# Two transformer blocks on one core: matmuls on zeros at the start, the FFN norm and its first unit by token halves, and a chunk-ordered copy of the residual

## The chip, the core and the metric

The kernel runs on one core of a Trainium2 chip. Its engines work side by side and wait for each other on semaphores: TensorE (PE in the profile, its weight loads PEld), VectorE (DVE), ScalarE (ACT), GpSimd (POOL), and SyncE (SP), which here issues nearly all DMA transfers, in program order. The metric is the device time of one execution in microseconds, the median of three runs. All data are fp32.

## The reference

256 tokens of width 1024 go through two blocks; cut to what matters here:

```
# first block
h = x
z = rms_norm(h, attn_norm) @ w_in                 # q, kv, gates, linear-attention parts
h = h + concat(o_nsa, o_gla) @ w_out
u = causal_dwconv(rms_norm(h, ffn_norm) @ w_up)   # w_up: 1024 x 5632
gate, up = split(u)
h = h + (silu(gate) * up) @ w_down
# second block
h = h + mixer_block(rmsnorm(h, norm1_g), ...)     # gated convolution, attention, w_o
# mixture of experts: 64 experts in 8 groups, 2 of the best group for each token
hf = rmsnorm(h, norm2_g)
g = argmax(hf @ w_group);  top 2 of (hf @ w_router)[g]
out[t] = h[t] + sum over its two experts e of weight * ((silu(x @ w1[e]) * (x @ w3[e])) @ w2[e])
```

## The kernel before, in words

Every engine has one program written out by hand; nothing is scheduled by a planner. SBUF holds the residual `h` (128 partitions x 2 token halves x 1024), the transposed normed rows `hT` (8 chunks of 128 features x 256 tokens) and `arena`, eleven slots of 4096 columns, 2 MiB each. Slots 4, 5, 9, 10 take the dense weights in turn; slots 0 to 2 and 6 to 8 hold activations, slot 3 constants and small parameters. PSUM has eight banks of 512 columns (`ps`).

A norm works by token halves: ACT sums squares (`squares`), DVE scales the rows into `xn` (`norm_rows`, L1457), PE turns 8 chunks of a half (`norm_turn`, L656), and DVE and ACT take them from PSUM into `hT` with the gain (`norm_take`, L1467 and L2252; L2254 for a norm taken by halves). Norm 0 is the first, ahead of w_in. Norm 1 is ahead of the FFN: PE ends the output projection (`wout`, L874), turns half 0, waits for half 1, turns it, waits for all of `hT`, and starts the FFN. The FFN has 11 units (`ffn_up`, L1019) of 32 matmuls 128x256, each unit on 2 x 128 columns of gate and of up. An fp32 matmul is two instructions in the trace, a transpose is one. A feature chunk c takes columns c, c+8, c+16, ... of the residual (the views `(n c)`), so a chunk is read at every eighth element.

The last stage is the mixture of experts, by 32 pairs of experts with 6 weight loads ("units") of 2 MiB for each pair, 192 in all, through the eleven slots of `MOE_SLOTS`. SP issues them in order, each when its slot is free (`moe_wait`). Unit 3 goes to arena slot 3; units 8 to 10 wait until the last projection `wo` has read its weights; units 11 and 12 go where units 0 and 1 were and wait for `up_half`, which PE gives when half of pair 0's up products are done.

Before the pairs comes routing. For token half 0 and then half 1: add the last projection to `h` (`add_last`, L2086), transpose (`turn_h`, L1253), router logits (L1265), top choices on DVE (L2099 to L2111, giving `assigned`), ranks on PE (L1288, L1359), slots (L2118) and one-hot selections on DVE (`choose`, L2127, giving `sel_ready`), and a gather of the rows by matmul with the selection (`gather_first`, L1307: 8 matmuls 128x128, so 16 instructions, for each half; the weights are chunks of `h`). Then pair 0: its up products (L1317), the residual put into PSUM with an identity matmul (L1387, four times 128x512), the gather for a later pair (`gather_slice`, L1300), down products (L1337), and so on.

## Time and profile before

| what | value |
|---|---|
| median of three runs | 1600.43 us (1600.11 to 1600.45) |
| the profiled execution's own time | 1606.55 us |
| its span in the profile | 1604.7 us |
| PE busy | 1296.9 us, 81% of the span |
| DVE, ACT, POOL busy | 431.8, 218.7, 13.9 us |
| bytes by DMA | 501.79 MB, mean 313 GB/s |
| mean granted TensorE clock | 0.911 of 2.4 GHz |

Busy shares are means over stages with different limits, so they are read beside the chain of work that ended last and beside short stretches. The profiled execution is 6 us longer than the median of the timed runs; places within it are given in us from its start.

### The profile page before, as it was taken

What the parts mean: (1) busy time and instruction counts of PE and PEld (TensorE: products, weight loads), DVE (VectorE), ACT (ScalarE), POOL (GpSimd) and SP (SyncE); (2) the same over time, 40 slices, a digit from 0 to 9 for tenths busy, and PEclk for the clock granted to TensorE, in tenths of its full rate; (3) what the DMA queues carried; (4) which work ended last, traced back from release to release, by engine and by line L of the source; (5) the groups of instructions that cost most, each with busy time, mean ns of one, the idle gap of its engine ahead of it and who ended that gap; (6) DMA issues with size and microseconds to landing.
All of it is one profiled execution on the core that took longest, in us unless ns stands there. A gap on an engine that the chain in (4) does not pass through costs nothing.

```text
span 1604.7 us, 15980 instructions
## 1 busy us (share of the span) xinstructions
PE 1296.9 (81%) x6657; PEld 722.4 (45%) x6657; DVE 431.8 (27%) x1017; ACT 218.7 (14%) x523; POOL 13.9 (1%) x26
## 2 busy tenths in 40 slices
PE   7999999999999999998657757657567577577576
PEld 4665688864488744554323323323223223223231
DVE  3344233384154566331110110110111111111111
ACT  3334323211022100210000000000000000000000
POOL 2000000000000000000000000000000000000000
PEclk9999999999999999999888888879879888888888
DMA  9441087412632457889999999999999999999996
GB/s 294 161 153 53 11 288 261 157 52 85 230 124 87 156 180 273 352 345 427 427 428 428 428 428 428 426 429 427 427 428 428 427 429 426 428 427 427 428 425 266
DMA packets 91393, 501.79 MB, mean 313 GB/s; under 512 B 6669, under 2 KB 34689, under 8 KB 65216
## 3 DMA queue, kind: packets, MB, share of 16 engines
q1 hardware_dynamic: 90560, 500.00, 76.8%
q0 software_dynamic: 768, 0.85, 0.4%
q8 instruction: 50, 0.82, 0.2%
q14 instruction: 15, 0.12, 0.0%
HBM read 499.78 MB, written 1.05 MB: 312 GB/s over the span
## 4 chain that ended last, share of the span: by engine, by line
PE 60%; DMA 35%; DVE 3%; ACT 1%; issue 1%; SPq 0%; ACTq 0%; DVEq 0%
DMA arena<-in_w 35%; PE ps L1317 9%; PE ps L1019 9%; PE ps L699 7%; PE ps L1193 6%; PE ps L694 5%; PE ps L1337 4%; PE ps L1300 4%; PE ps L1050 3%; PE ps L1346 2%; PE ps L874 2%; PE ps L1245 2%; DVE moe_turned L2191 1%; PE ps L1328 1%; PE ps L1090 1%
## 5 line engine op out<-in xcount | busy, mean ns | idle before, releaser
L1317 PE MATMUL ps<-arena,hT 128*32 128x512 f32 x2048 | 288.9, 727 | 255.4 <-DMA arena<-in_w 250.9
L1317 PEld LDWEIGHTS ps<-arena,hT 128*32 128x32 f32 x2048 | 80.6, 130 | 462.7 <-issue 462.7
L1019 PE MATMUL ps<-hT,arena 128*128 128x256 f32 x704 | 154.1, 382 | 1.0 <-ACT hT L2252 1.0
L2189 DVE TENSOR_TENSOR moe_hid<-moe_hid,ps 64x512 f32<-64x512 f32 x32 | 22.1, 689 | 484.4 <-ACT moe_hid L2536 484.4
L1337 PE MATMUL ps<-arena,moe_turned 128*32 128x512 f32 x1024 | 124.4, 629 | 25.1 <-DVE moe_turned L2191 25.1
L1019 PEld LDWEIGHTS ps<-hT,arena 128*128 128x128 f32 x704 | 135.1, 192 | 20.1 <-DVE hT L1467 1.3
L699 PE MATMUL ps<-hT,arena 128*128 128x256 f32 x512 | 113.9, 380 | 0.1
L2536 ACT ACTIVATE moe_hid<-ps 64x512 f32<-64x512 f32 x32 | 18.9, 589 | 679.6 <-PE ps L1317 679.6
L699 PEld LDWEIGHTS ps<-hT,arena 128*128 128x128 f32 x512 | 96.8, 190 | 15.0 <-issue 2.2
L694 PE MATMUL ps<-arena,hT 128*128 128x512 f32 x192 | 84.1, 594 | 0.0
L1193 PE MATMUL ps<-arena 128*128 128x512 f32 x176 | 77.0, 592 | 0.0
L1337 PEld LDWEIGHTS ps<-arena,moe_turned 128*32 128x32 f32 x1024 | 31.3, 114 | 93.2 <-issue 63.7
L1300 PEld LDWEIGHTS ps<-router_w,h 128*128 128x128 f32 x256 | 62.2, 334 | 11.7 <-issue 11.6
L2191 DVE COPY moe_turned<-ps 128x512 f32<-128x512 f32 x32 | 22.1, 692 | 167.0 <-PE ps L1328 167.0
L1300 PE MATMUL ps<-router_w,h 128*128 128x128 f32 x256 | 65.0, 407 | 0.0
L1346 PE MATMUL ps<-moe_y,moe_turned 64*128 64x512 f32 x256 | 63.6, 615 | 0.8 <-DVE moe_y L2193 0.8
L1300 PEld LDWEIGHTS ps<-sel_first,h 128*128 128x128 f32 x224 | 54.4, 334 | 10.6 <-issue 10.6
L2528 ACT ACTIVATE hT<-ps,gcol 128x128 f32<-128x128 f32 x124 | 35.5, 368 | 166.4 <-PE ps L1300 162.4
L1300 PE MATMUL ps<-sel_first,h 128*128 128x128 f32 x224 | 57.1, 408 | 0.0
L2193 DVE COPY moe_y<-ps 128x512 f32<-128x512 f32 x32 | 22.1, 692 | 128.3 <-PE ps L1337 128.3
L694 PEld LDWEIGHTS ps<-arena,hT 128*128 128x128 f32 x192 | 35.9, 190 | 43.5 <-issue 43.2
L1193 PEld LDWEIGHTS ps<-arena 128*128 128x128 f32 x176 | 33.3, 190 | 40.7 <-issue 38.7
(397 smaller groups left out, 1074.3 us busy)
## 6 DMA issues: line engine op xcount, KB each, us to landing
arena<-in_w SPq DMA_DIRECT2D x192, 2048.0 KB, 37.8
arena<-in_w_in SPq DMA_DIRECT2D x18, 2048.0 KB, 8.3
arena<-in_w_up SPq DMA_DIRECT2D x22, 1024.0 KB, 6.8
arena<-in_w_down SPq DMA_DIRECT2D x5, 2048.0 KB, 12.2
arena<-in_w_out SPq DMA_DIRECT2D x2, 2048.0 KB, 14.3
arena<-in_w_conv_out SPq DMA_DIRECT2D x2, 2048.0 KB, 8.5
arena<-in_w_attn_out SPq DMA_DIRECT2D x2, 2048.0 KB, 8.4
arena<-in_w_o SPq DMA_DIRECT2D x2, 2048.0 KB, 8.1
```

Source lines behind the costliest of these rows:

```text
L694: last = mm(ps[:, at, :], xT[:, c, bank * P:(bank + 1) * P], w[:, c, :], start=(c == 0), stop=(c == KC - 1))
L699: last = mm(o, w[:, c, q * P:(q + 1) * P], xT[:, c, :], start=(c == 0), stop=(c == KC - 1))
L874: last = mm(ps[:, at, :], x[:, half * P:(half + 1) * P], w[:, c, :], start=(c == 4), stop=(c == 3), skip_group_check=True)
L1019: last = mm(ps[:, 2 * s + a, g * S:(g + 1) * S], up[:, c, g, a * P:(a + 1) * P], hT[:, c, :], start=(c == 0), stop=(c == KC - 1))
L1050: return mm(ps[:, bank, :], x, w, start=(i == 0), stop=(i == NPAIR - 1))
L1193: last = mm(bank7(g, product), lhs, rhs, start=(c == 0 and product not in (2, 3)), stop=(c == 3), skip_group_check=True)
L1300: last = mm(ps[:, bank, i * P:(i + 1) * P], hview[:, half, c, :], sel[s // 2 % 2][:, half, :], start=(half == 0), stop=(half == 1))
L1317: last = mm(ps[k * CAP:(k + 1) * CAP, UP, :], x[:, c, (k % 2) * CAP:(k % 2 + 1) * CAP], w[:, at:at + DE], start=(c == 0), stop=(c == KC - 1))
L1337: last = mm(ps[k * CAP:(k + 1) * CAP, DN, :], a[:, m * 64 + (k % 2) * CAP:m * 64 + (k % 2 + 1) * CAP], w[:, at:at + 512], start=(m == 0), ...
L1346: last = mm(ps[:, 2 * half + n, :], sT[rows, half * P:(half + 1) * P], moe_y[rows, :], start=False, stop=False, skip_group_check=True)
L2191: v.tensor_copy(moe_turned[:, p % 2, :], ps[:, HT, :]).then_inc(aT_ready, 1)
L2528: last = a_(xg[s // 2 % 2][:, c, :], ps[:, bank, i * P:(i + 1) * P], ACT.Copy, scale=gcol[:, 3, c:c + 1])
```

## The change

The residual moves to a new tile `h_res` in arena slot 3 (`cmp_w2`, which was there, goes to another place); x is loaded into it, and all norms, additions and transposes use it. `h` becomes a copy of it with the columns in chunk order (chunk by chunk, 128 columns each), written by POOL in four pieces of 512 columns as `add_last` ends; the gathers read `h`. Slot 3 is thus busy until routing ends: it becomes the last of `MOE_SLOTS`, its load waits for `gathered`, and every other load of the first eleven moves up one unit. Of the four residual matmuls of pair 0, the two of half 0 move into routing; the two of half 1 stay, and read `h` in chunk order through a strided view. At the start PE multiplies zeros, four matmuls 128x512. Norm 1 is turned and taken by halves, half 0 within the last `wout`, and the first FFN unit is done in four parts by token halves (`first_up`).

```diff
-        MOE_SLOTS = [arena[:, i, :] for i in (0, 1, 2, 3, 4, 5, 6, 7, 9, 10, 8)]
+        MOE_SLOTS = [arena[:, i, :] for i in (0, 1, 2, 4, 5, 6, 7, 9, 10, 8, 3)]
...
-                sp.dma_start(h[:, half, :], t["x"][half * P:(half + 1) * P, :]).then_inc(x_in, 16)
+                sp.dma_start(h_res[:, half, :], t["x"][half * P:(half + 1) * P, :]).then_inc(x_in, 16)
...
                 if unit < 3:
                     sp.wait_ge(attn2_done, 1)
-                elif unit == 3:
-                    sp.wait_ge(merged, 1)
-                elif unit in (6, 7):
+                elif unit in (5, 6):
                     sp.wait_ge(m_turned, 4)
+                elif unit == NSLOT - 1:
+
+                    sp.wait_ge(gathered, 1)
                 elif unit < NSLOT:
-                    sp.wait_ge(dense_used, released(UNIT[{4: "wao0", 5: "wao1", 8: "wo0", 9: "wo1", 10: "wo1"}[unit]]))
+                    sp.wait_ge(dense_used, released(UNIT[{3: "wao0", 4: "wao1", 7: "wo0", 8: "wo1", 9: "wo1"}[unit]]))
...
+            for half in range(2):
+                for n in range(2):
+                    pool.wait_ge(bank_emptied_dve, emptied("D", PROD[f"wo_h{half}"], n))
+                    nc.gpsimd.tensor_copy(
+                        h[:, half, :].rearrange("p (c n) -> p n c", c=KC)[:, n * 64:(n + 1) * 64, :],
+                        h_res[:, half, n * 512:(n + 1) * 512].rearrange("p (n c) -> p n c", c=KC)).then_inc(h_moved, 1)
...
+            pe.wait_ge(zeroed, 5)
+            zeros = attT.rearrange("p a b -> p (a b)")
+            for _ in range(4):
+                mm(ps[:, 7, :], zeros[:, 0:P], zeros[:, 0:512], start=True, stop=True)
             pe.wait_ge(ident_in, 16)
...
-            wout(1, 1, False)
-            for n in range(2):
-                pe.wait_ge(bank_filled, filled(PROD["wout_h1"], n))
-                pe.sem_inc(dense_used, 1)
-            for half in range(2):
-                norm_turn(1, xn, half)
-            wait_hT(8)
...
+            wout(1, 1, False, lambda: norm_turn(1, xn, 0))
...
+            def first_up(a, half):
+
+                up = dense_at(RING_SLOT[u0]).rearrange("p (c g n) -> p c g n", c=KC, g=2)
+                for g in range(2):
+                    for c in range(KC):
+                        last = mm(ps[:, a, g * S + half * P:g * S + (half + 1) * P], up[:, c, g, a * P:(a + 1) * P],
+                                  hT[:, c, half * P:(half + 1) * P], start=(c == 0), stop=(c == KC - 1))
+                if half:
+                    last.then_inc(ff_filled, 1)
+
+            wait_hT(8)
+            first_up(0, 0)
+            for n in range(2):
+                pe.wait_ge(bank_filled, filled(PROD["wout_h1"], n))
+                pe.sem_inc(dense_used, 1)
+            norm_turn(1, xn, 1)
+            first_up(1, 0)
+            wait_hT(12)
+            first_up(0, 1)
+            first_up(1, 1)
...
-            hview = h.rearrange("p a (n c) -> p a c n", c=KC)
+            hview = h.rearrange("p a (c n) -> p a c n", c=KC)
...
             pe.wait_ge(sel_ready, 1)
+            pe.wait_ge(h_moved, 2)
             for s in range(2):
                 gather_first(s, 0)
             mm(ps[:, 7, 0:NE], ones, assign[:, 0, :], start=True, stop=False)
+            mm(ps[:, 0, :], ident, h_res[:, 0, 0:512], start=True, stop=False, skip_group_check=True)
             pe.wait_ge(assigned, 2)
...
+            mm(ps[:, 1, :], ident, h_res[:, 0, 512:1024], start=True, stop=False, skip_group_check=True)
             pe.wait_ge(sel_ready, 2)
+            pe.wait_ge(h_moved, 4)
...
-                    for half in range(2):
-                        for n in range(2):
-                            mm(ps[:, 2 * half + n, :], ident, h[:, half, n * 512:(n + 1) * 512], start=True, stop=False,
-                               skip_group_check=True)
+                    for n in range(2):
+                        rows = h[:, 1, :].rearrange("p (c n) -> p n c", c=KC)[:, n * 64:(n + 1) * 64, :]
+                        mm(ps[:, 2 + n, :], ident, rows, start=True, stop=False, skip_group_check=True)
...
             for half in range(2):
-                for n in range(2):
-                    add_rows(half, n)
+                add_rows(half, 0)
+                if half:
+                    norm_take(1, 0)
+                add_rows(half, 1)
                 dve.wait_ge(bank_emptied_dve, emptied("D", PROD[f"wout_h{half}"], 1))
                 norm_rows(1, xn, half)
-            norm_take(1)
+            norm_take(1, 1)
```

The order of PE's instructions shows where three of these stand. First, around norm 1, before (moving operand first, then the weights; 128x512 and so on is the output):

```order
L814 MATMUL ps<-arena 64x256 x2
L814 MATMUL ps<-arena 64x128 x2
L819 MATMUL ps<-arena 128x256
L874 MATMUL ps<-arena 128x512 x16
L656 MATMUL ps<-consts,arena 128x128 x16
L1019 MATMUL ps<-hT,arena 128x256 x32
```

and in the changed kernel, whose line numbers differ (L888 is `wout`, L666 `norm_turn`, L1044 `first_up`):

```order
L828 MATMUL ps<-arena 64x256 x2
L828 MATMUL ps<-arena 64x128 x2
L833 MATMUL ps<-arena 128x256
L888 MATMUL ps<-arena 128x512 x14
L666 MATMUL ps<-consts,arena 128x128 x8
L888 MATMUL ps<-arena 128x512 x2
L1044 MATMUL ps<-hT,arena 128x128 x16
L666 MATMUL ps<-consts,arena 128x128 x8
L1044 MATMUL ps<-hT,arena 128x128 x48
```

The 16 transposes are split in two groups of 8, the first two matmuls ahead of the end of `wout`, the second behind a quarter of the FFN's first unit, whose 32 matmuls of 256 columns are 64 of 128.

Second, at the end of routing, before, from the last rank matmuls (L1360, L1361) over the second gather (L1307) into pair 0:

```order
L1360 MATMUL ps<-moe_turned,consts 128x64
L1361 MATMUL ps<-moe_turned,consts 128x64
L1307 MATMUL ps<-sel_first,h 128x128 x8
L1317 MATMUL ps<-arena,hT 32x512 x32
L1387 MATMUL ps<-h,consts 128x512 x4
L1300 MATMUL ps<-router_w,h 128x128 x8
```

and in the changed kernel (L1390, L1395 and L1422 are the residual's matmuls, L1338 the gather, L1348 the up products):

```order
L1390 MATMUL ps<-arena,consts 128x512
L1392 MATMUL ps<-moe_turned,consts 128x64
L1393 MATMUL ps<-moe_turned,consts 128x64
L1394 MATMUL ps<-moe_turned,consts 128x64
L1395 MATMUL ps<-arena,consts 128x512
L1338 MATMUL ps<-sel_first,h 128x128 x8
L1348 MATMUL ps<-arena,hT 32x512 x32
L1422 MATMUL ps<-h,consts 128x512 x2
L1331 MATMUL ps<-router_w,h 128x128 x8
```

Two of the four residual matmuls now stand ahead of the second gather, one on each side of the rank matmuls; two stay behind pair 0's up products.

## Rows read from the trace of the kernel before

**Rows 1.** The page: span, and GB/s moved in 40 equal slices of it
```profile
span 1604.7 us, 15980 instructions
...
GB/s 294 161 153 53 11 288 261 157 52 85 230 124 87 156 180 273 352 345 427 427 428 428 428 428 428 426 429 427 427 428 428 427 429 426 428 427 427 428 425 266
```
**Rows 2.** The chain that ended last: start us, length us, what
```profile
474.24 1.75 PE ps L1155 x16
...
678.36 1.08 PE ps L1265 x8
...
681.52 4.02 PE ps L1307 x16
...
699.50 3.63 PE ps L1387 x8
...
731.87 22.01 DMA arena<-in_w
```
**Rows 3.** Stretches: us, busy by engine, granted PE clock, DMA share, GB/s
```profile
690.00:695.00 5.00, 4.05 (x32) 2.16 (x34) 3.15 (x13) 2.02 (x4) 0.00 (x0) 0.86 0.04 16
695.00:700.00 5.00, 5.00 (x46) 1.75 (x39) 2.63 (x12) 0.45 (x1) 0.00 (x0) 1.00 0.62 184
```
**Rows 4.** Timeline of SP's DMA issues: start us, length us, queue, line
```profile
678.33 1.09 SPq L568 DMA_DIRECT2D arena<-in_w  x2
...
696.11 4.26 SPq L568 DMA_DIRECT2D arena<-in_w  x4
```
**Rows 5.** Timeline around norm 1; in brackets idle before, and what ended it
```profile
162.34 14.00 PE L874 MATMUL ps<-arena 128*128 128x512 f32 x32 [0.86 <-ACT arena L2331]
...
171.65 0.75 DVE L1457 TENSOR_SCALAR arena<-h,rstd 128x1024 f32<-128x1024 f32 x1
...
178.51 0.75 DVE L1457 TENSOR_SCALAR arena<-h,rstd 128x1024 f32<-128x1024 f32 x1
...
179.32 1.97 PE L656 MATMUL ps<-consts,arena 128*128 128x128 f32 x8 [1.69 <-DVE arena L1457]
...
182.27 17.95 PE L1019 MATMUL ps<-hT,arena 128*128 128x256 f32 x73 [0.98 <-ACT hT L2252]
...
198.73 1.02 ACT L2396 ACTIVATE arena<-ps,arena 128x256 f32<-128x256 f32 x2 [3.17 <-PE ps L1019]
```
**Rows 6.** Stretches of the FFN's first unit, columns as in rows 3
```profile
184.00:186.00 2.00, 2.00 (x6) 1.55 (x6) 0.00 (x0) 0.00 (x0) 0.00 (x0) 0.50 0.00 0
186.00:188.00 2.00, 2.00 (x11) 1.70 (x10) 0.00 (x0) 0.00 (x0) 0.00 (x0) 0.94 0.00 0
```
**Rows 7.** ACT groups: line, operation, shapes, count | busy us, mean ns
```profile
L2254 ACT ACTIVATE hT<-ps,gcol 128x128 f32<-128x128 f32 x8 | 2.3, 369 | 5.9 <-PE ps L656 5.9
```
**Rows 8.** Timeline of the start
```profile
2.58 0.06 DVE L1446 MEMSET tail<- 128x1 f32 x1
...
9.28 3.39 PE L656 MATMUL ps<-consts,arena 128*128 128x128 f32 x16 [9.28 <-DVE arena L1457]
...
13.96 7.14 PE L716 MATMUL ps<-hT,arena 128*128 128x256 f32 x32 [1.29 <-DVE hT L1467]
```
**Rows 9.** Weight loads by shape: count | busy us, mean ns | idle before
```profile
L1307 PEld LDWEIGHTS ps<-sel_first,h 128*128 128x128 f32 x32 | 7.8, 334 | 1.1 <-DVE sel_first L2127 1.0
...
L850 PEld LDWEIGHTS ps<-arena 128*128 128x128 f32 x16 | 2.5, 188 | 1.4 <-issue 1.4
```
**Rows 10.** Timeline of the end of routing
```profile
678.24 0.69 DVE L2086 TENSOR_TENSOR h<-h,ps 128x512 f32<-128x512 f32 x1 [4.22 <-PE ps L1245]
...
684.42 0.23 DVE L2111 TENSOR_TENSOR moe_turned<-moe_turned 128x64 f32<-128x64 f32 x1
...
686.05 0.22 DVE L2118 SCALAR_TENSOR_TENSOR route<-ps,moe_turned 128x64 f32<-128x64 f32 x1 [1.26 <-PE ps L1359]
...
687.28 4.20 PE L1307 MATMUL ps<-sel_first,h 128*128 128x128 f32 x16 [0.89 <-DVE sel_first L2127]
...
692.42 7.07 PE L1317 MATMUL ps<-arena,hT 128*32 128x512 f32 x64 [0.94 <-DVE hT L2171]
```

More of the change, by code:

```diff
@@ L400, in norm_bank @@
         def norm_bank(k, c, half):
-            if k == 2:
-                return ps[:, 4 + 2 * half + c // 4, (c % 4) * P:(c % 4 + 1) * P]
-            bank = ((0, 1, 2, 3), (5, 6, 7, 2))[k][c // 2]
+            if k:
+                return ps[:, ((5, 6), (7, 2))[half][c // 4] if k == 1 else 4 + 2 * half + c // 4, (c % 4) * P:(c % 4 + 1) * P]
+            bank = c // 2
             return ps[:, bank, (c % 2) * S + half * P:(c % 2) * S + (half + 1) * P]
@@ L656, in norm_turn @@
                     last = turn(norm_bank(k, c, half), view[:, half, c, :], ident)
-                    if c % 4 == 3 if k == 2 else c % 2 and half:
+                    if c % 4 == 3 if k else c % 2 and half:
                         last.then_inc(xT_turned, 1)
@@ L865, in gla_turn, with wout @@
                 last.then_inc(gla_turned, 1)
-            def wout(half, n, gla):
+            def wout(half, n, gla, between=None):
                 w = slot_view(UNIT[f"wout{n}"])
@@ L875, in wout @@
                               skip_group_check=True)
+                    if between is not None and c == 2:
+                        between()
                 if not gla:
@@ L1021, in ffn_up @@
                     last.then_inc(ff_filled, 1)
-                    if a == 0 and not first:
+                    if a == 0:
                         pe.wait_ge(ff_filled, 2 * k)
@@ L1026, in _ @@
             u0 = U_FFN
-            ffn_up(0, dense_loads(u0), 0, first=True)
+            pe.wait_ge(dense_loaded[RING_SLOT[u0]], dense_loads(u0))
+            def first_up(a, half):
[16 more added lines that the diff above has]
+            first_up(1, 1)
             with nc.tensor.Fori(0, NPAIR // 2) as i:
@@ L1137, in _ @@
                         if a == "q0" and q % 2 == 0:
-                            wait_hT(12 + 2 * q)
+                            wait_hT(16 + 2 * q)
                         part(a, hT, True, q)
@@ L1252, in turn_h @@
                 for c in range(4):
-                    last = turn(ps[:, banks[c // 2], c * P:(c + 1) * P], h[:, half, (4 * n + c) * P:(4 * n + c + 1) * P], ident)
+                    last = turn(ps[:, banks[c // 2], c * P:(c + 1) * P], h_res[:, half, (4 * n + c) * P:(4 * n + c + 1) * P], ident)
                 last.then_inc(h_turned, 1)
@@ L1258, in logits @@
                 if n:
-                    pe.wait_ge(hT_dve, 17 + half)
+                    pe.wait_ge(hT_dve, 21 + half)
                 if n == half:
-                    pe.wait_ge(hT_act, 17 + 2 * half)
+                    pe.wait_ge(hT_act, 21 + 2 * half)
                 else:
-                    pe.wait_ge(hT_act, 17 + half)
+                    pe.wait_ge(hT_act, 21 + half)
                 for c in range(4 * n, 4 * n + 4):
@@ L1784, in add_rows2 @@
             def add_rows2(half, n, what):
-                o = h[:, half, n * 512:(n + 1) * 512]
+                o = h_res[:, half, n * 512:(n + 1) * 512]
                 return v.tensor_tensor(o, o, what, ALU.add)
@@ L2084, in add_last @@
                 b = filled_bank(f"wo_h{half}", n)
-                o = h[:, half, n * 512:(n + 1) * 512]
+                o = h_res[:, half, n * 512:(n + 1) * 512]
                 v.tensor_tensor(o, o, b, ALU.add).then_inc(bank_emptied_dve, 1)
@@ L2237, in squares @@
                 to = moe_y[:] if junk is None else junk[:, half, n * 512:(n + 1) * 512]
-                then(a_(to, h[:, half, n * 512:(n + 1) * 512], ACT.Square,
+                then(a_(to, h_res[:, half, n * 512:(n + 1) * 512], ACT.Square,
                         accum_out=ssq[:, half, n:n + 1]))
@@ L2386, in _ @@
                     squares(half, n, xn)
-            norm_take(1)
+                    if half and not n:
+                        norm_take(1, 0)
+            norm_take(1, 1)
             def ffn_step(k, s):
```

21 lines of the change are left out of this document (11 added, 10 removed).

## The prediction

> **What bounds the kernel now.** I read the page's rate of transfers first. From the nineteenth slice (722 us) to the last but one it stands at 425 to 429 GB/s [rows 1]: a flat top. From there the kernel ends when 192 expert loads of 2 MiB have come through, one in 4.91 us at 427 GB/s. The chain agrees: from the first rows' arrival up to 731.87 it holds PE and a little DVE and ACT, then a DMA of weights ends each pair's wait [rows 2]. So PE time after 732 us is worth nothing, and the question is when the transfers begin to run without a gap. The stretches show it: at 690 to 695 they move 16 GB/s, at 695 to 700 184 GB/s [rows 3], that is 5 x 184/427 = 2.15 us of full flow, which began at 697.85. SP's timeline shows why: the last two of the first eleven units go out at 678.33, unit 11 only at 696.11, when pair 0's first half is done [rows 4]; it flows 1.74 us after its issue. So the end is 697.85 plus bytes, and 697.85 hangs on PE's chain from the start of the kernel. Each us that PE saves ahead of 692 moves the end by a us, if nothing else holds unit 11.
>
> Below, times are those of the old trace; each step gives its own shift.
>
> **Zeros at the start.** 16 transposes take 3.39 us [rows 8], against 1.75 us for 16 at 474 us [rows 2]: the first ones run at 1.2 GHz, half of 2.4, after PE has done nothing for 9.28 us. The rows of half 1 come during them, and the first matmul waits 1.29 us for `hT` till 13.96 [rows 8]. The zeros may begin after the memsets, 2.65 us; 8 instructions of 512 columns cost 0.87 us each at half speed (twice the 14.00/32 = 0.44 of `wout` [rows 5]), so they end between 6.2 and 9.6 us. If the clock is then up, the 8 transposes of half 1 take 0.87 instead of about 1.6 us, and DVE and ACT begin some 0.4 us earlier. I take 0.4 us. Bounds: 0 (the clock stays low, and transposes of half 0 shifted to 9.6 still mostly end before half 1 comes) and 0.7 (the whole difference).
>
> **Norm 1 and the first unit.** Before: `wout` ends at 162.34 + 14.00 = 176.34; half 0's transposes; PE waits 1.69 us for the rows of half 1, written at 178.51 + 0.75; transposes 1.97 us; 0.98 us for `hT`; the first unit begins at 182.27, and ACT takes its second part at 198.73 [rows 5], so PE ended it at about 198.65. That is 16.4 us, because the clock stands at 0.50 until 186 and is full again only then [rows 6]: after the wait PE runs at 1.2 GHz.
>
> After: half 0's rows are there at 172.40 [rows 5], so the 8 transposes stand in `wout` without a wait and lengthen it by 8 x 0.109 (1.75/16 [rows 2]) = 0.87, to 177.21. They start after half of the last `wout`, at 174.6, and end at 175.5; ACT then needs 4 x 0.369 = 1.48 us [rows 7], till about 177.0, while PE does the other two matmuls. So `wait_hT(8)` is nearly free. Then 64 matmuls 128x128 = 128 instructions. No row has this form. It is bounded by the transposes, 0.109 each, and by the router logits, 1.08/8 = 0.135 [rows 2], which load the same weights for fewer columns in a group so short that filling and draining count. I take 0.112, near the lower end, because long groups are what the first unit has. A part (32 instructions) takes 3.58 us, so the first ends at 180.8; half 1's rows, later by the 0.87 us, come at 180.13, so the other 8 transposes (0.87) wait for nothing, and the next part of 3.58 us covers DVE and ACT taking half 1. PE ends the unit at 177.21 + 0.87 + 128 x 0.112 = 192.4 instead of 198.65: 6.2 us. Bounds: 6.7 at 0.109, 3.3 at 0.135. PE has no gap in it, so no drop of the clock either; if a gap like that of 1.69 us came back, so would the slow clock behind it, which costs about 2 us (from 182.27 till past 186 at half speed). From here to routing everything hangs on PE, and the loads of that stretch wait for PE's releases, so they move with it.
>
> **The copy and the gathers.** A gather's weights, every eighth element of `h`, load in 334 ns against 188 ns for packed ones [rows 9], and a group of 16 instructions takes 4.02 us [rows 2], 0.251 each. In chunk order I price them at 0.112 again, 1.8 us (1.75 to 2.2 by the bounds above). The first group then ends at 683.3 instead of 685.5, one residual matmul (two instructions, 2 x 3.63/8 = 0.91 us [rows 2]) at 684.5, just ahead of `assigned` at 684.42 + 0.23. The rank matmul thus goes at once; before, DVE got the ranks only at 686.05, 1.4 us later [rows 10]. Two instructions at 0.135 and as much again for two handovers make 0.55, so selections and second gather come 0.85 us earlier, at 686.43; the other residual matmul fits between. The gather saves another 2.4, and pair 0 begins at 692.42 - 3.25 = 689.17. Unit 11 is released 696.11 - 692.42 = 3.69 later, at 692.86, and could flow at 694.6.
>
> The second gather now also waits for POOL's last copy, which may start when DVE's last addition ends, 678.93 [rows 10]: it has 7.5 us. No POOL copy is in the trace. DVE takes 0.69 us for such a piece, and ten times that would still be hidden, so I cost it at nothing. [...]
>
> **The slot.** Unit 10 now waits for the first four matmuls of the second gather, issued at about 687.4. The two loads issued at 678.33 are done at 690.2 (16 GB/s is 0.2 us of flow after 690 [rows 3]), so unit 10 follows them directly, 690.2 to 695.1, and unit 11 behind it at 695.1, not 694.6. The transfers' empty stretch, which was 690.2 to 697.85, is filled by a load that earlier lay before 666. Gain: 697.85 - 695.1 = 2.75, I take 2.8 us. Bounds: 3.2, if bytes flow a little closer; -1.0, if the gathers stay at 0.251 and the residual matmuls only delay them.
>
> **The rest.** Two residual matmuls less after pair 0's up products, and 2 us less for every later gather, lie behind the transfers. The two that stay read `h` with a stride of 128 elements; at the price of the strided weights (0.251 per 128 columns) they take 4 x 1.0 instead of 4 x 0.45 us. The Trainium skill, SBUF — State Buffer, section "Door 1: The DMA port swizzle", says that consecutive reads from one 16-byte line run at full rate and each new line costs, which speaks against this view too; by the packed rate or by that one the sum is the same, since the transfers of units 11 to 14 cover it, and without them it would be 2.2 us. Moved parameters and changed counts of semaphores add no instruction.
>
> **Sum.** 0.4 + 6.2 + 2.8 = 9.4 us: of the profiled span 1604.7 [rows 1], 1595.3, and of that execution's own time 1606.55, 1597.2. The timed median lies 6.1 us below the latter; the same us come off it: 1600.4 - 9.4 = 1591.0 us.
>
> **Rivals.** (1) Small matmuls cost 0.135: the second step gives 3.3, the sum is 6.5, 1593.9 us. For it: the logits' rows; against it: the transposes. 11 in 100. (2) The transfers restart no earlier (unit 10's late release, a held DVE chain or gathers that stay slow): 0.4 + 6.2 = 6.6, 1593.8 us. For it: two conditions, release and gather, must both come before 693; against it: they clear it by only some us, but each by itself. 12 in 100. (3) Nothing moves, because the transfers are bound from earlier on: 1600.4. Against it: the empty stretch at 690. 5 in 100. (4) Slower: POOL's last copy takes the wait. The second gather could start 0.85 + 2.4 + 6.2 us after 686.43 and the kernel be as fast as before, so it decides from a copy of 17 us, 24 times DVE's 0.69; at 25 us it is 8 us slower, 1608. Nothing speaks for it but the want of a row. 4 in 100. The forecast: 66 in 100, with 1589.5 to 1592.5 as its own range; 2 in 100 for the rest.
>
> **How the numbers follow.** Lowest sum by the bounds: 0.7 + 6.7 + 3.2 = 10.6, 1589.8; I go to 1589.0, as the stretch at the low clock need not be equally long in each execution. Highest that the cases (1) and (2) give with no gain at the start: 0 + 3.3 + 0, 1597.1. Range 1589 to 1597. A measurement of this kernel can tell about 0.2%, 3.2 us, from no change, so faster means below 1597.2: the forecast, (1) and (2), 0.89; within, 0.07, with (3); slower 0.04.
>
> **What would show it.** In the new profile: the first big matmul at 13.5; the unit of 128 small instructions ending near 192, with the granted clock at 1.00 from 172 to 195; gathers of 16 instructions in 1.8 us; pair 0 at 682.6 (689.17 less 6.6); no stretch under 400 GB/s after about 674. I am wrong if the small matmuls or the strided ones hold PE where it is the bound, if POOL's copies last longer than 7 us, or if the transfers still pause after unit 9.

## The result, and the profile after

| | median of the timed runs | its runs | ratio to the kernel before |
|---|---|---|---|
| before, same comparison | 1604.59 us | 20, all but one 1600.1 to 1607.3 | |
| after | 1597.62 us | 20, 1593.5 to 1602.4 | 0.9963 [0.9951, 0.9974] |

The change makes the kernel faster by 0.37%, 5.9 us of 1604.6 (4.2 to 7.9 by the interval; the plain medians differ by 7.0). The forecast was 9.4 us and a time of 1591.0, in 1589 to 1597; the measured 1597.62 lies above that range. The sign was right, the time was not. Two things went into the miss, and the rest of the document takes them apart: the level from which 9.4 was subtracted, and 2.4 to 3.5 us of the gain. One run of before, at 1930.25 us, and one of a later experiment, at 4159.82, were in a slow state and count in no ratio.

The profiled execution of the changed kernel took 1600.05 us, its span 1598.3. First the engines' rows at the start, read on PE's timeline (start, duration, line, operation; in brackets the wait ahead and what ended it). The zeros are L721, the transposes L666, the first big group L730 (before: L716 in [rows 8]); behind it comes the unit `kv_tok` (L704, before L694).

```profile
2.73 5.97 PE L721 MATMUL ps<-arena 128*128 128x512 f32 x8 [2.73 <-DVE tail L1480]
9.22 1.13 PE L666 MATMUL ps<-consts,arena 128*128 128x128 f32 x8 [0.52 <-DVE arena L1491]
11.21 1.16 PE L666 MATMUL ps<-consts,arena 128*128 128x128 f32 x8 [0.86 <-DVE arena L1491]
```

The zeros do what they were to do: 16 transposes cost 2.3 us instead of 3.39. Then the chain of work that ended last (start, duration, work), from the first big group to pair 0:

```profile
13.69 8.83 PE ps L730 x32
...
24.94 6.88 PE ps L704 x16
...
106.50 5.27 PE ps L709 x16
...
163.83 12.29 PE ps L888 x28
176.12 0.89 PE ps L666 x8
177.00 1.72 PE ps L888 x4
178.72 3.57 PE ps L1044 x32
182.29 0.88 PE ps L666 x8
183.17 10.72 PE ps L1044 x96
193.89 124.34 PE ps L1029 x576
...
341.75 23.46 PE ps L1081 x54
...
666.98 6.88 PE ps L1276 x16
...
682.14 2.05 PE ps L1338 x16
685.12 7.07 PE ps L1348 x64
...
718.97 27.67 DMA arena<-in_w
```

Three more lines from the chain of the profile of before:

```profile
23.52 6.88 PE ps L694 x16
...
346.13 23.46 PE ps L1050 x54
...
671.34 6.88 PE ps L1245 x16
```

The first big group starts 0.27 us earlier than before, and takes 8.83 us where it took 7.14 [rows 8]. So the next unit starts at 24.94, not 23.52, and `wout` at 163.83 instead of 162.34 [rows 5]: 1.5 us lost. From `wout` on, the forecast's second step stands in the rows: the transposes and the 128 small instructions (3.57 + 10.72 us, 0.1117 each) follow each other without a gap, and the unit ends at 193.89, 30.06 us after `wout`'s start. Before it was about 198.65 - 162.34 = 36.31, its end read from ACT's row [rows 5]. The gathers take 2.05 us instead of 4.02 and 4.20 [rows 2, 10].

The granted clock (PEclk, in parts of 2.4 GHz) by stretches of the same execution says why the group is long. The columns are stretch, its length, busy time of PE, PEld, DVE, ACT, POOL with their instructions, PEclk, DMA share, GB/s:

```profile
10.00:14.00 4.00, 1.82 (x14) 1.44 (x13) 2.71 (x6) 1.99 (x6) 1.82 (x3) 1.00 1.06 253
14.00:18.00 4.00, 4.00 (x12) 3.20 (x11) 0.00 (x0) 0.89 (x1) 0.00 (x0) 0.57 0.98 263
...
100.00:106.00 6.00, 6.00 (x58) 5.06 (x58) 3.73 (x16) 1.06 (x3) 0.00 (x0) 0.74 0.01 2
...
182.00:186.00 4.00, 4.00 (x38) 4.00 (x37) 1.13 (x4) 1.14 (x4) 0.94 (x2) 1.00 0.41 86
```

After 182 us the clock is at its upper level (2.4 GHz), where it stood at 0.50 before [rows 6]. But at 14 to 18 us it is now mostly at the lower one (1.2 GHz), and around 102 us again. Last the transfers from 676 us on, same columns:

```profile
676.00:680.00 4.00, 3.92 (x28) 3.28 (x28) 3.51 (x19) 1.24 (x1) 0.00 (x0) 1.00 0.90 371
680.00:684.00 4.00, 3.91 (x25) 2.83 (x24) 2.45 (x16) 1.45 (x8) 0.00 (x0) 1.00 1.04 442
684.00:688.00 4.00, 3.06 (x30) 1.13 (x32) 3.15 (x13) 1.74 (x3) 0.00 (x0) 1.00 0.95 401
688.00:692.00 4.00, 4.00 (x40) 1.26 (x32) 2.64 (x12) 0.00 (x0) 0.00 (x0) 1.00 1.02 414
692.00:696.00 4.00, 4.00 (x12) 1.26 (x8) 0.69 (x1) 0.59 (x1) 0.00 (x0) 1.00 1.02 430
```

The empty stretch of [rows 3] is gone: from 680 us no stretch of 4 us is under 400 GB/s. The forecast had that from about 674 us on; 676 to 680 has 371. POOL's copies, the work without a row before, are four:

```profile
L646 POOL COPY h<-arena x4: 1063/1083/1092, 650.2 to 674.6; 128x512 f32<-128x512 f32 x4
```

1.08 us each; the last ends at 675.7, and the second gather starts at 682.14. These copies read packed rows and write at a stride of 128 elements; packed on both sides, in a kernel further down, one takes 0.61 us.

The mean granted clock of the whole execution fell from 0.911 to 0.884, although the kernel got faster. With strided gathers and all else of the change it is 0.917, and PE is busy for 1294 us instead of 1230: most of what packed gathers save lies behind 719 us, where PE waits for transfers anyway. A mean over the kernel says nothing of the stretches that set the time.

### The profile page after: what moved, and what is told of

It is laid out like the page before. It is cut to its first block, busy times and chain, and to the rows that moved or that the text cites. A ratio compares the mean times of both kernels' runs of the same rounds, so it can differ in the third digit from the quotient of the medians.

```text
span 1598.3 us, 16137 instructions
## 1 busy us (share of the span) xinstructions
PE 1230.1 (77%) x6729; PEld 658.9 (41%) x6729; DVE 432.5 (27%) x1021; ACT 218.9 (14%) x527; POOL 18.3 (1%) x30
## 4 chain that ended last, share of the span: by engine, by line
PE 58%; DMA 38%; DVE 3%; ACT 1%; issue 1%; SPq 0%; ACTq 0%; DVEq 0%
DMA arena<-in_w 37%; PE ps L1348 9%; PE ps L1029 8%; PE ps L709 7%; PE ps L1224 6%; PE ps L704 5%; PE ps L1368 4%; PE ps L1081 3%; PE ps L1331 2%; PE ps L1377 2%; PE ps L888 2%; PE ps L1276 2%; PE ps L1044 1%; DVE moe_turned L2227 1%; PE ps L1359 1%
## 5 line engine op out<-in xcount | busy, mean ns | idle before, releaser
L1348 PE MATMUL ps<-arena,hT 128*32 128x512 f32 x2048 | 287.8, 725 | 324.4 <-DMA arena<-in_w 320.5
L1348 PEld LDWEIGHTS ps<-arena,hT 128*32 128x32 f32 x2048 | 79.9, 131 | 531.0 <-issue 531.0
L1029 PE MATMUL ps<-hT,arena 128*128 128x256 f32 x640 | 138.3, 379 | 0.0
L1368 PE MATMUL ps<-arena,moe_turned 128*32 128x512 f32 x1024 | 117.8, 601 | 25.1 <-DVE moe_turned L2227 25.1
L1029 PEld LDWEIGHTS ps<-hT,arena 128*128 128x128 f32 x640 | 121.7, 190 | 16.3
L709 PE MATMUL ps<-hT,arena 128*128 128x256 f32 x512 | 115.6, 384 | 0.1
L709 PEld LDWEIGHTS ps<-hT,arena 128*128 128x128 f32 x512 | 98.1, 193 | 15.4 <-issue 2.3
L704 PE MATMUL ps<-arena,hT 128*128 128x512 f32 x192 | 84.1, 595 | 0.0
L1224 PE MATMUL ps<-arena 128*128 128x512 f32 x176 | 77.0, 593 | 0.0
L704 PEld LDWEIGHTS ps<-arena,hT 128*128 128x128 f32 x192 | 36.0, 190 | 43.4 <-issue 43.2
L1799 DVE SCALAR_TENSOR_TENSOR arena<-ps,arena 128x255 f32<-128x255 f32 x44 | 21.0, 478 | 83.7 <-ACT arena L2434 83.7
L1081 PE MATMUL ps<-arena 128*128 128x512 f32 x96 | 42.3, 593 | 0.0
L1377 PEld LDWEIGHTS ps<-moe_y,moe_turned 64*128 64x128 f32 x256 | 22.1, 186 | 42.7 <-issue 41.0
L1331 PEld LDWEIGHTS ps<-router_w,h 128*128 128x128 f32 x256 | 29.9, 192 | 12.7 <-issue 12.7
```

What stands on the lines that cost most here:

```text
L704: last = mm(ps[:, at, :], xT[:, c, bank * P:(bank + 1) * P], w[:, c, :], start=(c == 0), stop=(c == KC - 1))
L709: last = mm(o, w[:, c, q * P:(q + 1) * P], xT[:, c, :], start=(c == 0), stop=(c == KC - 1))
L1029: last = mm(ps[:, 2 * s + a, g * S:(g + 1) * S], up[:, c, g, a * P:(a + 1) * P], hT[:, c, :], start=(c == 0), stop=(c == KC - 1))
L1081: return mm(ps[:, bank, :], x, w, start=(i == 0), stop=(i == NPAIR - 1))
L1224: last = mm(bank7(g, product), lhs, rhs, start=(c == 0 and product not in (2, 3)), stop=(c == 3), skip_group_check=True)
L1331: last = mm(ps[:, bank, i * P:(i + 1) * P], hview[:, half, c, :], sel[s // 2 % 2][:, half, :], start=(half == 0), stop=(half == 1))
```

## The experiments

Theory 1, from the rows above: the zeros cost 1.4 us, because they raise the clock early and the pauses behind them (0.52, 0.86, 1.32 us) let it fall under the first big group. Rival: the low clock has nothing to do with the zeros and lies elsewhere in each execution. Of the next four kernels three were made for that, and one for the second step of the forecast.

**No zeros.**

```
-            pe.wait_ge(zeroed, 5)
-            zeros = attT.rearrange("p a b -> p (a b)")
-            for _ in range(4):
-                mm(ps[:, 7, :], zeros[:, 0:P], zeros[:, 0:512], start=True, stop=True)
```

> The changed kernel without its four multiplications of zeros; all else stays. Theory: the zeros are what costs 1.4 us at the start. They raise the granted clock before the rows come, and the pauses behind them (0.52, 0.86 and 1.32 us) let it fall again under the first big group. Without them the 16 transposes take 3.4 us at half speed, the first big matmul starts at 13.9 to 14.0, its 32 instructions take 7.14 us (changed kernel: 8.83) with the clock at 1.00, the first instruction of the next unit (kv_tok) starts at 23.5 instead of 24.94, and pair 0 at 683.7 instead of 685.12; the whole 1.4 us less than the changed kernel. Rival: the fall has nothing to do with the zeros (it comes and goes between executions, or follows from something else in the change): the 32 instructions still take about 8.8 us and kv_tok starts at 25 or later.

Measured: 1602.52 us, 0.9974 [0.996, 0.9988] of before. The chain:

```profile
14.04 8.83 PE ps L726 x32
...
25.28 6.88 PE ps L704 x16
```

The group takes 8.83 us without a single zero, and kv_tok (L704) starts later than with them. Theory 1 fell; what the rival says of this kernel is what came.

**Zeros through all pauses.** `fill(n, cols)` multiplies zeros n times; it stands behind the four and around the transposes.

```
+            def fill(n, cols):
+                for _ in range(n):
+                    mm(ps[:, 7, 0:cols], zeros[:, 0:P], zeros[:, 0:cols], start=True, stop=True)
...
+            fill(4, 512)
+            fill(1, 256)
             pe.wait_ge(ident_in, 16)
-            for half in range(2):
-                norm_turn(0, xn, half)
+            norm_turn(0, xn, 0)
+            fill(2, 256)
+            norm_turn(0, xn, 1)
+            fill(3, 256)
             wait_hT(4)
```

> The changed kernel with more zeros: one matmul of 256 columns behind the four, two between the transposes of half 0 and of half 1, three behind those of half 1, so that TensorE pauses nowhere before the first big group. Theory (the pauses behind the zeros let the clock fall): the clock stands at 1.00 from about 8 to 24 us, the 32 instructions of the first big group take 7.14 us, start at 13.7 to 13.9, and kv_tok starts at 23.2 to 23.4, 1.6 us before the changed kernel's 24.94 and a little before the old kernel's 23.52. Rival (having been busy early itself makes the clock fall, whatever lies between): the group still takes 8.8 us and kv_tok starts at 25.

Measured: 1593.82 us, 0.9926 [0.9912, 0.994] of before. PE's timeline of its start:

```profile
9.32 1.13 PE L666 MATMUL ps<-consts,arena 128*128 128x128 f32 x8 [0.34 <-DVE arena L1498]
10.29 1.03 PE L723 MATMUL ps<-arena 128*128 128x256 f32 x4
11.16 1.14 PE L666 MATMUL ps<-consts,arena 128*128 128x128 f32 x8
12.13 1.46 PE L723 MATMUL ps<-arena 128*128 128x256 f32 x6
13.62 7.14 PE L737 MATMUL ps<-hT,arena 128*128 128x256 f32 x32
```

No pause between the transposes and the group, and the group takes 7.14 us. The low clock near 102 is gone too, which I had not expected; the clock reads 1.00 up to 700 us. One profile can't say whether the filled pauses did it; further ones follow.

**Zeros alone, in the kernel before** (the four lines above, added to it).

> The kernel before with the four multiplications of zeros and nothing else of the change. Theory (zeros followed by pauses cost 1.4 us): the first big group starts at 13.7 but takes 8.8 us instead of 7.14, kv_tok starts at 24.9 instead of 23.52, wout at 163.8 instead of 162.34; the whole 1.4 us longer, less than its measurement can tell. The forecast's step: kv_tok at 23.1, 0.4 us earlier than before. Rival (the fall belongs to something else of the change): kv_tok at 23.1 to 23.5.

Measured: 1601.58 us, 0.9972 [0.9961, 0.9983]. kv_tok at 23.12, after a group of 7.14 us: the forecast's own step, 0.4 us. With nearly the same pauses as in the changed kernel (0.45, 0.67 and 1.32 us) the clock did not fall, so the pauses alone don't decide it.

**The first unit whole again.** `first_up` without its argument `half` multiplies both token halves at once, 256 columns; norm 1 itself is still turned by halves. Its definition is left out here.

```
...
-            wait_hT(8)
-            first_up(0, 0)
             for n in range(2):
                 pe.wait_ge(bank_filled, filled(PROD["wout_h1"], n))
                 pe.sem_inc(dense_used, 1)
             norm_turn(1, xn, 1)
-            first_up(1, 0)
             wait_hT(12)
-            first_up(0, 1)
-            first_up(1, 1)
+            first_up(0)
+            first_up(1)
```

> The changed kernel with its first up unit multiplied whole: both token halves wait for all of hT, 64 instructions of 256 columns as before the change, behind half 1's transposes; norm 1 itself still goes by halves. Theory (the gain of 6.2 us is work put into the waits, and with the waits the low clock is avoided too): TensorE waits 2 to 3 us for half 1's rows and another 1 for hT, the clock falls to 0.50 for some 4 us, and the unit ends at 200 to 201.5 instead of 193.89; all behind it up to pair 0 is 6.2 to 7.4 us later, and the whole as much slower than the changed kernel. Rival 1 (the waits return but the clock stays at 1.00): the unit ends at 198.5 to 199. Rival 2 (small instructions or the order of the transposes make the gain, not the waits): it ends below 196.

Measured: 1604.55 us, 0.999 [0.9975, 1.0005]. In its profile the unit ends at 198.78, 36.73 us after `wout`'s start instead of 30.06: 6.7 us, as the theory says. By the median, the rest of the change alone is not told from no change. This kernel starts word for word as the changed one does, and its first group took 7.14 us where that one's took 8.83.

So theory 2: at a few places the clock is low in some executions and high in others, with the same program. The next four tested that, and the last step of the forecast.

**The changed kernel, and the one with zeros through, once more.**

> The changed kernel once more, beside the other three of this call. Theory (how fast TensorE is in the first group and around 102 us is drawn anew in every execution, and the zeros have little say in it): the first big group takes 7.14 or 8.83 us and kv_tok starts at 23.2 or 24.9; in the other two kernels of this call that share its start as well, in some one and in some the other. Rival (the program decides): 8.83 us and 24.94 again. From kv_tok on the rest repeats: the unit of 128 small instructions takes 14.3 us in either case, and the gathers 2.05 us.

> The changed kernel with zeros through all pauses before the first big group, once more, now beside the changed kernel on one chip. Theory (without pauses the clock never falls ahead of the routing, in every execution): the clock stands at 1.00 up to 700 us, kv_tok starts at 23.2, wout at 158.9, pair 0 at 680.2, and the whole is 4.5 to 6.5 us less than the changed kernel's. Rival (the clean profile was a lucky draw): a fall near 102 or 139 us is back, wout starts at 160.4 to 162, and the medians differ by 2 to 3 us.

Measured beside each other: 1600.07 us, 0.997 [0.9952, 0.9989], and 1595.43 us, 0.9945 [0.9924, 0.9966]. The chain of the changed kernel's second profile:

```profile
13.72 7.14 PE ps L730 x32
...
103.23 3.65 PE ps L709 x16
...
137.24 1.34 PE ps L814 x6
138.58 1.58 PE ps L802 x8
...
160.53 12.28 PE ps L888 x28
...
338.44 23.46 PE ps L1081 x54
...
681.79 7.07 PE ps L1348 x64
```

Same program, but the first group is short, the work at 102 us is at full speed (L709 x16 took 5.27 us in the first profile), and two groups near 137 us are slow instead (L802 x8 took 0.86 then). `wout` starts 3.3 us earlier, and so does all behind it; the span is 1595.2 instead of 1598.3. Theory 2 stands. The kernel with zeros through had a high clock at all these places the second time as well (`wout` at 158.93 and 158.85). By the medians it is 4.6 us faster than the changed kernel beside it, though the two intervals overlap; it has the lowest medians of this study.

**Gathers from every eighth element.** POOL copies `h` in its own order, `hview` is `(n c)` again, the residual of half 1 is read packed.

```
-                        h[:, half, :].rearrange("p (c n) -> p n c", c=KC)[:, n * 64:(n + 1) * 64, :],
-                        h_res[:, half, n * 512:(n + 1) * 512].rearrange("p (n c) -> p n c", c=KC)).then_inc(h_moved, 1)
+                        h[:, half, n * 512:(n + 1) * 512], h_res[:, half, n * 512:(n + 1) * 512]).then_inc(h_moved, 1)
...
-            hview = h.rearrange("p a (c n) -> p a c n", c=KC)
+            hview = h.rearrange("p a (n c) -> p a c n", c=KC)
```

> The changed kernel with POOL's copies in the order of h itself, so that the gathers' weights are again every eighth element, and the two residual matmuls of half 1 packed. Theory (the gathers' price is the stride, and it moves pair 0): a group of 16 takes 4.0 us instead of 2.05; from the first gather's start to pair 0 10.8 us pass instead of 8.0; the residual matmuls take 1.8 instead of 3.65 us; unit 11 is issued 2.9 us later than 688.8 and the transfers stand still for 2 to 3 us behind unit 10; the whole 2 to 3 us slower than the changed kernel, within the noise of the two medians. Rival (the transfers are what they are, unit 10 covers it): no empty stretch behind 676 us, no difference.

Measured: 0.9977 [0.9963, 0.999]. Gathers of 4.02 and 4.07 us; from the last `wo` product's start to pair 0 21.8 us instead of 18.1. The transfers do stand still behind unit 10 (same columns as above, 205 GB/s where the changed kernel has 442):

```profile
680.00:684.00 4.00, 3.06 (x17) 2.89 (x18) 0.87 (x3) 2.42 (x5) 0.00 (x0) 1.00 0.68 205
```

The medians, 1599.05 and 1600.07, don't show it: the strided kernel is even 1 us faster, and the places of the low clock move an execution by more. So it was repeated with the quiet start, the zeros through all pauses:

> The changed kernel with zeros through the pauses of the start, and the gathers from h in its own order, every eighth element. Now both kernels have a quiet start, so that a difference of 2 us can show in the medians. Theory (unit 11 is issued 2.9 to 3.7 us later and the transfers stand still behind unit 10): pair 0 at 683.9 instead of 680.2, 680 to 690 us at about 280 GB/s instead of 410, and the whole 2 to 3.5 us slower than the kernel with zeros through (1593.8 and 1595.4 in its two runs). Rival (the transfers make it up, as the like medians of the strided and the plain kernel in the last runs have it): within 1 us.

Measured: 1599.13 us, 0.9977 [0.9964, 0.9989], against 1593.82 and 1595.43 with packed gathers, which ran on other chips: 3.7 to 5.3 us by the medians, 5 to 8 by the ratios, though this interval touches the upper end of [0.9924, 0.9966], that of the second. Pair 0 comes at 683.89 instead of 680.2, and 680 to 684 us has 188 GB/s. So the gathers' price and the standstill of the transfers are shown twice; what they are worth in the whole time is not settled, as the two pairs of medians differ in sign.

**POOL's last copy twelve times.**

```
+                    for k in range(12 if half and n else 1):
+                        if k:
+                            copied.then_inc(h_copied, 1)
+                            pool.wait_ge(h_copied, k)
```

> The changed kernel with POOL's last copy made twelve times over, some 13 to 14 us instead of 1.09. Theory (the copy is hidden because it has 7.5 us between the last addition of DVE and the second gather; what is over 7.5 us is paid): the last copy ends 13 to 14 us after it starts, the second gather and pair 0 come 5.5 to 6.5 us later against the last wo matmul than in the changed kernel, unit 10 with them, and the whole is 5 to 6 us slower than the changed kernel. Rival (unit 10 or something else is the bound, and the gather has more room): less than 3 us.

Measured: 1605.81 us, 1.0009 [0.9995, 1.0024], 5.7 us over the changed kernel. POOL's and PE's timelines:

```profile
672.88 13.52 POOL L650 COPY h<-arena 128x512 f32<-128x512 f32 x12 [8.71 <-DVE arena L2127]
```

```profile
686.55 3.75 PE L1343 MATMUL ps<-sel_first,h 128*128 128x128 f32 x16 [1.29 <-POOL h L650]
691.25 8.96 PE L1353 MATMUL ps<-arena,hT 128*32 128x512 f32 x64 [0.94 <-DVE hT L2212]
```

The gather starts 13.7 us after the last copy's start, where the changed kernel has 7.5: 6.2 us late, so some 7.4 of the 13.5 us are hidden. Behind the wait PE runs slower (the gather in 3.75 us instead of 2.05, pair 0's products in 8.96 instead of 7.07), so that pair 0 comes 7.9 us late. The forecast's rival (4) has its place and its limit; the real copy uses 1.08 of 7.5 us.

**With the quiet start, part by part.** The zeros through the pauses, in the kernel before and nothing else of the change:

> The kernel before, with zeros through the pauses of the start and nothing else of the change: the quiet base without norm 1 by halves, without the copy and the slot. Theory (with the start clean the rest of the change is worth the wait of norm 1, 3.4 us, plus 2.5 us whenever the clock falls behind it, plus 2.8 us at the routing): kv_tok at 23.2; from wout's start to the first down product (L1054 here) 181.3 us where the clock stays up and 183.8 where it falls, against 177.9 in the kernel with halves; pair 0 at 686.5 to 689; the whole 6 to 9 us slower than the kernel with zeros through the pauses and the whole change, so 1600 to 1604 us, 2 to 5 us less than the kernel before. Rival (zeros through the pauses bring the whole of the 10 us, the rest of the change nothing): within 2 us of the changed kernel with zeros through.

Measured: 0.9997 [0.9983, 1.0012], 1602.42 us: on a quiet start the rest of the change is worth 7 to 8.6 us by the medians (against 1595.43 and 1593.82, which ran on other chips). What zeros alone give to the median is not settled: 4.5 us with four, nothing with all pauses filled; in the rows of the start it is 0.4 us. The change without zeros gave 4.2, so the parts by the medians don't add up to the 5.9 of the whole. With the unit whole, and with its waits filled; `fill_ident(n)` multiplies the identity n times, 128 columns each, into a bank that the unit overwrites:

> The changed kernel with zeros through the pauses of the start, and the first up unit whole again behind all of hT. Theory (the pause before half 1's rows costs 3.9 us by itself; a fall of the clock behind it, when it comes, 2.7 more): the unit ends 3.9 to 6.7 us later than 188.98, as 2 x 0.9 and 13.9 us or 1.98 and 15.6 us; the whole 4 to 7 us slower than with halves (1598 to 1602). Rival (only the clock makes the difference, the waits lie elsewhere anyway): 2.7 us or less.

> As the kernel with the unit whole, and both waits around the transposes of half 1 filled with products of the identity (12 of 128 columns, 2.7 us, and 5, 1.1 us), which the unit overwrites. The waits are as long as they were, only the engine does not stand still. Theory (the clock falls because TensorE stands still, and that is worth 2.7 us): transposes of half 1 in 0.88 us, the 64 instructions of the unit in 13.9 us, granted clock 1.00 from 172 to 195, unit end at 192.5 to 193, 3.5 to 4 us later than with halves in every execution, the whole 3.5 to 4 us slower than with halves. Rival (the fall is set by something else than standing still): transposes 1.98 us and the unit 15.6 us again, end at 195.5.

```
+            fill_ident(12)
             norm_turn(1, xn, 1)
+            fill_ident(5)
             wait_hT(12)
             first_up(0)
```

Measured: 1600.27 us, 0.9988 [0.9974, 1.0001], and 1600.92 us, 0.9982 [0.9969, 0.9995]. The chain of the first, then of the second:

```profile
176.77 1.19 PE ps L666 x8
...
179.26 16.69 PE ps L1051 x64
```

```profile
177.03 2.92 PE ps L1061 x24
179.95 1.03 PE ps L666 x8
...
182.29 14.05 PE ps L1051 x64
```

From `wout`'s start to the unit's end: 36.99 us with the waits empty, 34.34 with them filled, 30.05 with halves. So of the 6.9 us that the halves save in these rows, 4.3 are waiting and 2.65 are the clock behind it, and the dummy products bring back the second part alone. That is one profile each: the medians, 1600.27 without dummy products and 1600.92 with them, show no gain.

**The kernel before, and the changed one, profiled again** (one execution each, all four on one chip).

> The kernel before, profiled a second time. Theory (the half-speed stretches are drawn anew): at least one of the four places differs from the first profile, where the first group was fast (7.14), 102 and 137 were slow by 1.5 us each and the unit behind norm 1 by 2.5; wout starts anywhere from 159.2 to 164.2. Rival (the program sets them): kv_tok at 23.52, wout at 162.34, the first down product at 346.13 again, within 0.2 us.

> The kernel before, a third profile: as for the second. By the theory the three profiles differ among themselves by 1.5 us or more at wout or at the first down product.

> The changed kernel, a third profile. Theory: wout at 158.9 to 163.9, drawn; from wout to the first down product 177.9 us as in every profile with halves so far, because no wait is left there to draw from. Rival: 163.83 or 160.53 again for a reason in the program.

> The changed kernel, a fourth profile: as for the third; the stretch from wout to the first down product 177.9 us again.

The chain of the second profile of before:

```profile
14.11 7.14 PE ps L716 x32
...
105.19 5.32 PE ps L699 x16
...
162.58 14.02 PE ps L874 x32
...
181.97 138.39 PE ps L1019 x640
...
343.88 23.46 PE ps L1050 x54
```

The 640 instructions of the FFN take 138.39 us, where the profile of before that the forecast used has 140.34: in this execution the unit behind norm 1's wait ran at full speed, with the wait still there. The other profiles differ too, the two of each program on this one chip among them, so neither the program nor the chip sets how fast these places are. Its span is 1599.0 us, 0.7 from the changed kernel's first profile, so these two profiles alone would have said that the change does nothing.

All chains, as differences of starts in them (us). "102" is from the 32 instructions of 1.89 us (L921, L937) to ACT's piece at 130 us, "137" from there to `wout`, "norm 1" from `wout` to the first down product, "routing" from the last `wo` group to pair 0, "rest" from that group to the span's end:

| profile | first group | 102 | 137 | norm 1 | routing | rest |
|---|---|---|---|---|---|---|
| before (1st) | 7.14 | 33.43 | 31.04 | 183.79 | 21.08 | 933.4 |
| before (2nd) | 7.14 | 35.10 | 29.47 | 181.30 | 21.00 | 929.9 |
| before (3rd) | 8.64 | 33.43 | 31.04 | 183.76 | 21.08 | 931.5 |
| zeros alone | 7.14 | 31.85 | 31.06 | 181.30 | 21.08 | 932.9 |
| before, zeros through | 7.14 | 31.86 | 31.04 | 183.75 | 21.09 | 932.8 |
| after (1st) | 8.83 | 35.08 | 29.47 | 177.92 | 18.14 | 931.3 |
| after (2nd) | 7.14 | 31.86 | 31.05 | 177.91 | 18.13 | 931.5 |
| after (3rd) | 7.14 | 33.43 | 31.04 | 177.93 | 18.15 | 928.0 |
| after (4th) | 8.83 | 35.04 | 29.47 | 177.92 | 18.14 | 928.4 |
| no zeros | 8.83 | 35.05 | 29.47 | 177.91 | 18.14 | 933.8 |
| zeros through (1st) | 7.14 | 31.85 | 29.48 | 177.91 | 18.14 | 929.9 |
| zeros through (2nd) | 7.14 | 31.86 | 29.47 | 177.92 | 18.13 | 932.4 |
| unit whole | 7.14 | 35.05 | 29.47 | 184.59 | 18.14 | 927.2 |
| unit whole, zeros through | 7.14 | 31.86 | 29.47 | 184.85 | 18.13 | 928.3 |
| the same, waits filled | 7.15 | 33.44 | 31.04 | 182.20 | 18.14 | 929.3 |
| gathers strided | 7.15 | 31.86 | 29.47 | 177.91 | 21.82 | 932.6 |
| gathers strided, zeros through | 7.14 | 31.86 | 29.47 | 177.93 | 21.84 | 931.7 |
| last copy twelve times | 7.15 | 35.09 | 29.47 | 177.91 | 26.02 | 938.8 |

At the first four places the numbers repeat to 0.06 us or jump by 1.5 to 3.2 (the slow first group has 8.64 and 8.83): each place has two or three values for one program. The first three columns are fixed by no version. With halves "norm 1" has one value in all ten profiles, and with the old norm 1 it has two. The places are not drawn one by one: a "102" of 33.4 comes with a slow "137" in all four profiles that have it, one of 35.1 with a fast "137" in all six. And five of the six profiles with the pauses filled have the shortest "102", against three of the twelve others.

## Why the prediction missed, by its steps

**Zeros.** Right in size: where the first group is fast, kv_tok starts at 23.07 to 23.32 with four zeros and at 23.52 and 23.67 without, 0.4 us earlier; where it is slow, at 24.94 and 24.82 against 25.28 and 25.26, 0.4 again. What I didn't know is that the group is slow in some executions of either kernel (2 of 4 profiles without zeros, 2 of 8 with four, none of 6 with the pauses filled). That is 1.5 to 1.7 us, four times the step itself.

**Norm 1 and the first unit.** Price (0.1117 for 0.112), order and absence of waits came as forecast. The term of 6.2 us was mis-sized as an effect on the median: from `wout` to the first down product the change saves 183.77 - 177.92 = 5.85 us where the clock falls behind the old wait, and 181.30 - 177.92 = 3.38 where it doesn't. Of five profiles with the old norm 1, three have the fall and two have not, so the term comes to 4.9 us in their mean. I had read "the clock stands at 0.50 until 186" [rows 6] as a property of the kernel. The reason given for the changed kernel, no gap and so no drop, held at this place in all ten profiles with halves, but not as a rule: near 102 us the clock dropped without a gap.

**Copy, gathers, slot.** The mechanism held: gathers 2.05 us (forecast 1.8), selections 0.80 us earlier (0.85), pair 0 2.92 us earlier against the last `wo` group (3.25), and unit 10 fills the empty stretch. From the last `wo` group to the span's end it is 932.1 us (mean of five profiles) before and 930.0 (ten profiles with packed gathers) after: 2.1 us with a standard error of 0.9, forecast 2.8. The two profiles with strided gathers have 932.1 again, as if without packed gathers nothing of it were left; two profiles are few. The real copy on POOL costs nothing, with some 6 us to spare. The two strided residual matmuls take 3.63 us (L1422 x4) where the packed ones take 1.92; that they are hidden, as forecast, no run tested by itself. The Trainium skill, SBUF — State Buffer, section "Door 1: The DMA port swizzle", speaks against such a view, and by that rule the trace agrees in direction: twice the time.

**The sum.** What the same place at the same clock gives is 0.4 + 3.4 + 2.1 = 5.9 us; that the ratio gives 5.9 too is chance. The rest hangs on the low clock: added over the four places, above the shortest value of each, the three profiles of before lose 5.6, 3.2 and 7.1 us, the four of the changed kernel 4.9, 1.6, 3.1 and 4.9. Their means, 5.3 and 3.6, differ by 1.7, all of it norm 1's: the other three places lose 3.7 and 3.6. That makes 7.6 us in all where the forecast had 9.4, beside 5.9 [4.2, 7.9] and 4.8 [1.8, 7.7] measured in the two comparisons. The means of so few profiles are rough.

**The level.** The step that failed most is the one by which "the same us come off" the median: 9.4 from 1600.4. The three runs that gave 1600.43 agreed to 0.3 us, yet of the 20 runs of before in the result's comparison, which hold these three, the other 17 took longer, 16 of them 1600.63 to 1607.33, and the medians of all four comparisons were 1603.4 to 1606.25. The profiled 1606.55 us was nearer to the middle than they were. 1604.59 - 9.4 would have been 1595.2, inside the range; so 4.2 of the 6.6 us are the level, and 2.4 (3.5 by the ratio) the gain.

What puts the clock down at a place is not settled. That pauses have a part is likely but not shown: with the pauses of the start filled the first group was fast in 6 of 6, against 8 of 12 otherwise, and with norm 1's waits filled (one profile) the fall behind them did not come, while with the waits empty and the unit whole it came in both. So few profiles could fall this way by chance. And near 102 us PE is busy throughout (6.00 of 6 us in the stretch above), and equal programs differ. The Trainium skill, TensorE: Matmul & The Clock Gate, section "What's actually happening", says that the watch over TensorE's activity runs freely and doesn't start over with a kernel; that would make the same program fall at one place or another by its luck, and the table agrees with it, but no run here set that phase on purpose.

## What to carry to other kernels

A profile is one throw of the clock: before pricing "PE runs at 1.2 GHz here", look whether a second profile of the same program has it, and count it by its share. Where TensorE waits, the surest gain is to put the work itself there (3.4 us in every profile). Dummy products returned 2.65 us in the one profile that has them there, and nothing that the medians show. And three runs that agree to 0.3 us say little of the median when the kernel's runs lie up to 7 us apart: subtract a forecast from a level that many runs gave, and test small parts on a version that has been made quiet first.

## What the runs showed of the hardware that was not expected

- The clock column can read 1.00 where TensorE is slow: in the kernel without zeros at 14 to 18 us, while 32 instructions took 8.83 us instead of 7.14. Durations decide. The Trainium skill, TensorE: Matmul & The Clock Gate, section "Seeing it yourself", warns that the clock events of a trace can be unreliable; the trace agrees.

```profile
14.00:18.00 4.00, 3.96 (x11) 3.28 (x12) 0.00 (x0) 1.24 (x1) 0.00 (x0) 1.00 0.98 293
```

- TensorE can be slow behind short waits: in the kernel with the unit whole and a quiet start, 2.92 and 1.32 us of waiting were followed by 64 instructions in 16.69 us, where they took 14.05 with the waits filled. It is no rule: two of five profiles with the old norm 1 have its waits and no fall.
